# A 2-D DFT between two layers of a diffusion backbone: order of the two transforms, and half of the frequencies by symmetry

## The edit

The token transform now comes first. It acts on the rows of x as they are, split into high and low parts in five pieces; its matrix holds cosines of frequencies 0 to 128 and sines of 1 to 127, and each of its token rows is multiplied by the inverse norm of that token before the matrix is split. The tokens of the second half lie in reversed order (x, the rotary table and the output are permuted outside). The result has channels on partitions, so no transpose is made; the gain (1 + scale) is put on when it is split, and the shift is added to frequency 0 alone. The channel transform then yields the frequencies 0 to 128 (a group's two cosine and sine halves); the other token frequencies are filled with the same numbers at the mirrored channels, in four copies for each part.

```diff
+        def raise_x(n):
+            src, hi, _ = split_part(n)
+            act.wait_ge(x_blk, 8 + (2, 4, 6, 7, 8)[n])
...
+            act.activation(hi, src, ACT.Copy).then_inc(xs_hi, 1)
+        def scale_lines(tt):
+            act.wait_ge(token_scale, tt + 1)
+            act.activation(dft_hi[:, tt, 0:T], dft[:, tt, 0:T], ACT.Copy, scale=rstd[:, tt, 1:2]).then_inc(pos_hi, 1)
...
+        def raise_y(q):
+            act.wait_ge(y_mm, q + 1)
+            for n, (dst, src) in enumerate(y_moves(q, h_hi)):
...
+                act.activation(dst, src, ACT.Copy).then_inc(yhi_ready, 1)
...
             if q == 1:
-                for b in range(4):
-                    normed(q, 1, b)
+                lower_lines(1)
+                lower_x(2)
+                lower_x(3)
+                lower_x(4)
...
+        def lower_z(q):
...
+            for i in range(4):
+                kt = 4 * q + i
+                dve.wait_ge(zhi_ready, 4 * q + i // 2 * 2 + 2)
+                nc.vector.scalar_tensor_tensor(z_lo[:, slot, i, :, 1:P], lines_split(kt), a_col[:, 3, kt:kt + 1],
+                                               z_hi[:, slot, i, :, 1:P].bitcast(F32), ALU.mult, ALU.subtract).then_inc(z_ready, 1)
...
+            step(nc.vector.tensor_tensor(ends[:, :, :], sums, a_col[:, 3, kts].unsqueeze(2).to_broadcast([P, 4, 2]), ALU.mult))
+            step(nc.vector.scalar_tensor_tensor(ends[:, :, 0], mod_col[:, 96 + 4 * q:100 + 4 * q], float(T), ends[:, :, 0], ALU.mult,
+                                                ALU.add))
+            step(nc.vector.tensor_copy(ends_hi, ends[:, :, :]))
+            nc.vector.tensor_tensor(ends_lo, ends[:, :, :], ends_hi.bitcast(F32), ALU.subtract).then_inc(z_ready, 1)
+        def lower_y(q):
+            for n, ((dst, src), (hi, _)) in enumerate(zip(y_moves(q, h_lo), y_moves(q, h_hi))):
...
+                nc.vector.tensor_tensor(dst, src, hi.bitcast(F32), ALU.subtract).then_inc(y_ready, 1)
...
         for l in range(2):
             if l == 1:
...
+                lower_z(0)
+                lower_z(1)
+                split_lo(first)
+                split_lo(first + 1)
+                ada_step(8, 0)
+                lower_z(2)
+                lower_y(0)
+                lower_z(3)
+                lower_y(1)
+                split_lo(first + 2)
+                split_lo(first + 3)
+                ada_step(8, 1)
+                lower_y(2)
+                lower_y(3)
+                ada_step(8, 2)
...
+                def along_tokens(q, tt):
+                    pe.wait_ge(pos_lo, tt + 1)
+                    pe.wait_ge(xs_lo, (q // 2 + 1, (3, 3, 4, 5)[q])[tt])
+                    for i in range(4):
+                        kt = 4 * q + i
+                        ins = three(lines_of(kt), token_part(tt, 0, kt), token_part(tt, 1, kt), dft_hi[:, tt, 0:T], dft_lo[:, tt, 0:T],
+                                    tt == 0 and i % 2 == 0, tt == 1)
...
+                def along_channels(q):
+                    pe.wait_ge(z_ready, 5 * q + 5)
...
+                    for a in range(2):
+                        for part in range(2):
+                            at = T + P * (2 * a + part)
+                            cols, to = ((slice(0, P + 2), slice(0, P + 2)), (slice(P + 2, T + 2), slice(0, P)))[part]
+                            for k in range(2):
+                                ins = three(mixed(q)[:, a, :, to], dft_hi[:, k, at:at + P], dft_lo[:, k, at:at + P],
+                                            lines_hi[:, :, k, cols], lines_lo[:, :, k, cols], part == 0 and k == 0, part == 1 and k == 1)
                     ins.then_inc(y_mm, 1)
...
+                along_tokens(0, 0)
+                pe.wait_ge(mod_ready, COLS[7] + 1)
+                along_tokens(1, 0)
                 pe.wait_ge(x_blk, 8 + 6)
                 turn_row(6, range(2), 0)
+                pe.wait_ge(x_blk, 8 + 8)
+                turn_row(6, range(2, 4), 0)
+                along_tokens(0, 1)
+                along_tokens(1, 1)
+                pe.wait_ge(row_ready, row_full(6))
+                along_tokens(2, 0)
+                along_tokens(2, 1)
...
+                along_channels(0)
+                pe.wait_ge(z_ready, 10)
+                along_tokens(3, 0)
+                along_tokens(3, 1)
+                for i in range(1, 4):
+                    along_channels(i)
...
+                        if b == 0 and k % 4 == 0:
+                            pe.wait_ge(y_ready, k + 4)
                         for tt in range(2):
                             block_unit(2, 2 * b + tt, k)
```

More of the change, by code:

```diff
@@ L65 @@
 FIRST_ON_VECTOR = (2, 5, 8, 11, 14)
+LINE_BANK = (4, 6, 2, 6)
+MIX_BANK = (0, 4, 2, 6)
 def step_slices(l):
@@ L216, in norm_count @@
 def norm_count(q, tt, b):
-    return (0, 7, 15)[q] + 4 * tt + b + 1 - (q in BLOCKED and tt == 1 and b > 1)
+    return 7 * (q // 2) + 4 * tt + b + 1 - (tt == 1 and b > 1)
 def hT_count(q, i):
-    return 16 * q + 2 * i + 2 - (q // 2 + 1 if q in BLOCKED else 1)
+    return 16 * (q // 2) + 2 * i + 2 - (q // 2 + 1)
 def row_count(v, b):
@@ L236 @@
 V_C, V_CC, V_MIX, V_MLP = 0, 16, 32, 64
+TOKENS = np.concatenate([np.arange(P), np.arange(T - 1, P - 1, -1)])
 N_MISC = 96
@@ L284, in layer_block @@
     eps_col = sb("eps_col", [P, 2])
+    ends_of = sb("ends_of", [P, 2, 4, 2])
     assert base[0] <= nc.sbuf_usable_end, base[0]
@@ L328, in layer_block @@
     u = place("u", [P, FT, T], F32, shared)
[L330 to L334, removed]
+    z_hi = place("z_hi", [P, 2, 4, 2, P + 2], F32R, shared + 35072)
+    z_lo = place("z_lo", [P, 2, 4, 2, P + 2], F32R, shared + 8192)
+    dft = place("dft", [P, 2, 3 * T], F32, shared + 16640)
+    dft_hi = place("dft_hi", [P, 2, 3 * T], F32R, shared + 22784)
+    dft_lo = place("dft_lo", [P, 2, 3 * T], F32R, shared + 28928)
+    x0 = place("x0", [P, 2, D], F32R, shared + 49152)
+    x1 = place("x1", [P, 4, 2, 512], F32R, hh_at + 16384)
     late_hi = place("late_hi", [P, 2, NC], F32R, hh_at)
@@ L453, in layer_block @@
     zhi_ready = sem("zhi_ready")
+    z_padded = sem("z_padded")
+    xs_hi = sem("xs_hi")
+    xs_lo = sem("xs_lo")
+    token_scale = sem("token_scale")
+    pos_hi = sem("pos_hi")
+    pos_lo = sem("pos_lo")
     z_ready = sem("z_ready")
@@ L492, in w_slot, with split_part, lines_of, lines_split @@
         return w_hi[:, s % SPLIT, :], w_lo[:, s % SPLIT, :]
-    def z_bank(g, nt):
-        return ps[:, 2 * (g % 2) + nt, 0:2 * P + 4].rearrange("p (a n) -> p a n", a=2)
+    def split_part(n):
+        if n < 2:
+            cols = slice(1024 * n, 1024 * (n + 1))
+            return x_tm[:, 0, cols], x0[:, 0, cols], x0[:, 1, cols]
+        if n == 2:
+            return x_tm[:, 1, 0:1024].rearrange("p (b c) -> p b c", b=2), x1[:, 0:2, 0, :], x1[:, 0:2, 1, :]
+        return x_tm[:, 1, 512 * (n - 1):512 * n], x1[:, n - 1, 0, :], x1[:, n - 1, 1, :]
+    def lines_of(kt):
+        return ps[:, LINE_BANK[kt // 4] + kt % 4 // 2, (kt % 2) * T:(kt % 2 + 1) * T]
+    def lines_split(kt):
+        return lines_of(kt).rearrange("p (h n) -> p h n", h=2)[:, :, 1:P]
+    def mixed(q):
+        return ps[:, MIX_BANK[q]:MIX_BANK[q] + 2, :].rearrange("p a (g n) -> p a g n", g=2)
+    def y_moves(q, part):
+        src = mixed(q)
+        dst = part[:, 4 * q:4 * q + 4, :].rearrange("p (g a) t -> p a g t", a=2)
+        return ((dst[:, :, :, 0:P], src[:, :, :, 0:P]), (dst[:, 0, :, P:T], src[:, 1, :, 1:P + 1]),
+                (dst[:, 1, :, P:T], src[:, 0, :, 1:P + 1]), (dst[0:1, :, :, P:T], src[0:1, :, :, 1:P + 1]))
     def turned_bank(m):
@@ L579, in _ @@
                 if b == 5:
-                    sp.wait_ge(xT_ready, 16 * l + 8)
+                    sp.wait_ge(xT_ready, 8 * l + 8)
                     load_bias((4, 9)[l])
@@ L949, in modulate @@
         def modulate(q, i, bank, shift, gained):
-            act.wait_ge(xT_ready, 8 * q + i + 1)
+            act.wait_ge(xT_ready, 4 * q + i + 1)
             if i == 0:
                 act.wait_ge(a_ready, gained)
-            if 8 * q + i >= 4:
-                act.wait_ge(hl_ready, 8 * q + i - 3)
+            if 4 * q + i >= 4:
+                act.wait_ge(hl_ready, 4 * q + i - 3)
             for k in range(2):
@@ L970, in scaled, with raise_z @@
                 act.activation(y_rows[:, tt, cols], y_rows[:, tt, cols], ACT.Copy, scale=rstd[:, tt, 1:2]).then_inc(fin_act, 1)
+        def raise_x(n):
+            src, hi, _ = split_part(n)
+            act.wait_ge(x_blk, 8 + (2, 4, 6, 7, 8)[n])
+            if n >= 2:
+                act.wait_ge(slice_done, 2 * P_DOWN[0] - QKV + (120 if n == 2 else 128))
+            act.activation(hi, src, ACT.Copy).then_inc(xs_hi, 1)
+        def scale_lines(tt):
+            act.wait_ge(token_scale, tt + 1)
+            act.activation(dft_hi[:, tt, 0:T], dft[:, tt, 0:T], ACT.Copy, scale=rstd[:, tt, 1:2]).then_inc(pos_hi, 1)
+        def raise_z(q):
+            if q >= 2:
+                act.wait_ge(y_mm, q - 1)
+            for i in range(4):
```

(160 more changed lines are left out.)

## The computation

```python
h = rms_norm(x, norm_mix_g[1]) * (1 + sc1) + sh1          # sh1, sc1: from c @ ada_w[1]
hg = h.reshape(b, n, 8, 256)                              # 8 groups of 256 channels
y = jnp.fft.fftn(hg, axes=(1, 3), norm="ortho").real      # over 256 tokens and 256 channels
x = x + g1 * (y.reshape(b, n, 2048) @ fourier_w_o)        # "the projection" below
x = x + g2 * (square(relu((rms_norm(x, norm_mlp_g[1]) * (1 + sc2) + sh2) @ w1[1])) @ w2[1])
```

## The kernel as it stood

| | |
|---|---|
| median of 3 runs | 2028.52 us (2027.25 to 2031.09) |
| span of the profiled execution | 2029.5 us |
| TensorE (PE) busy | 1987.3 us, 98% of the span |
| VectorE (DVE) busy | 1377.8 us, 68% |
| ScalarE (ACT) busy | 969.6 us, 48% |
| DMA | 542.81 MB, mean 267 GB/s |

### Profiler output for the unedited kernel

One profiled execution on the slowest core, in us unless ns is written; L12 is line 12 of the kernel. 1 busy time (PEld: TensorE's weight loads), 2 busy tenths in 40 slices (PEclk: granted clock), 3 DMA queues, 4 the chain that ended last, 5 costly groups with the idle time before them and its releaser, 6 DMA issues.

```text
span 2029.5 us, 25333 instructions
## 1 busy us (share of the span) xinstructions
PE 1987.3 (98%) x10364; PEld 1623.1 (80%) x10364; DVE 1377.8 (68%) x1403; ACT 969.6 (48%) x1266; POOL 111.3 (5%) x196
## 2 busy tenths in 40 slices
PE   6999989999999999999999999999999999999998
PEld 4677756678888888888888787788888888888886
DVE  3667998769867787777578768876666455545546
ACT  6433565455544455444444343554455455444444
POOL 1111011100000000000000000000000000000000
PEclk9999999999999999999999999999999999999999
DMA  9998768849989898788578639777776565555653
GB/s 359 344 378 327 270 253 301 334 155 326 354 284 355 308 368 336 274 312 315 201 282 345 240 127 329 270 261 252 258 250 228 187 208 189 197 194 189 217 195 124
DMA packets 152262, 542.81 MB, mean 267 GB/s; under 512 B 9393, under 2 KB 10577, under 8 KB 114641
## 3 DMA queue, kind: packets, MB, share of 16 engines
q1 hardware_dynamic: 119312, 335.77, 47.2%
q0 software_dynamic: 31744, 201.34, 26.9%
q10 hardware_dynamic: 1090, 4.09, 0.5%
HBM read 535.91 MB, written 2.10 MB: 265 GB/s over the span
## 4 chain that ended last, share of the span: by engine, by line
PE 88%; DMA 6%; DVE 4%; issue 1%; ACT 1%; POOL 0%; SPq 0%; ACTq 0%; DVEq 0%; POOLq 0%
PE ps L1992 13%; PE ps L1926 11%; PE ps L1929 11%; PE ps L1930 11%; PE ps L1990 11%; PE ps L1993 6%; PE ps L1989 5%; PE ps L1742 4%; PE ps L1743 4%; PE ps L1744 4%; DMA ada_raw<-in_ada_w 2%; PE ps L2151 1%; DMA raw<-in_fourier_w_o 1%; PE ps L1807 1%; PE ps L2098 1%; DVE w_lo L1129 1%
## 5 line engine op out<-in xcount | busy, mean ns | idle before, releaser
L1129 DVE TENSOR_TENSOR w_lo<-raw,w_hi 128x1024 fp32r<-128x1024 f32 x616 | 748.7, 1222 | 497.0 <-ACT w_hi L687 496.8
L687 ACT ACTIVATE w_hi<-raw 128x1024 fp32r<-128x1024 f32 x616 | 649.1, 1059 | 852.2 <-PE ps L1930 345.4
L1992 PE MATMUL ps<-hh,w_hi 128*128 128x512 f32 x1088 | 426.8, 398 | 1.7 <-DVE hh L1552 1.7
L1926 PE MATMUL ps<-w_hi,hh 128*128 128x512 f32 x992 | 386.1, 389 | 0.6 <-DVE w_lo L1129 0.6
L1930 PE MATMUL ps<-w_hi,hh 128*128 128x512 f32 x992 | 385.9, 389 | 0.0
L1929 PE MATMUL ps<-w_lo,hh 128*128 128x512 f32 x992 | 385.9, 389 | 0.0
L1990 PE MATMUL ps<-hh,w_hi 128*128 128x512 f32 x960 | 380.1, 396 | 0.0
L1993 PE MATMUL ps<-hh,w_lo 128*128 128x256 f32 x1088 | 302.8, 278 | 0.0
L1989 PE MATMUL ps<-hh,w_lo 128*128 128x256 f32 x960 | 267.6, 279 | 0.0
L1993 PEld LDWEIGHTS ps<-hh,w_lo 128*128 128x128 f32 x1088 | 205.3, 189 | 40.9
L1926 PEld LDWEIGHTS ps<-w_hi,hh 128*128 128x128 f32 x992 | 186.2, 188 | 40.3 <-DVE w_lo L1129 1.4
(11 more groups left out here) (239 smaller groups left out, 1668.4 us busy)
## 6 DMA issues: line engine op xcount, KB each, us to landing
raw<-in_mlp_w SPq DMA_DIRECT2D x256, 1024.0 KB, 5.3
ada_raw<-in_ada_w POOLq DMA_DIRECT2D x151, 1024.0 KB, 6.0
spare<-in_ada_w POOLq DMA_DIRECT2D x29, 1024.0 KB, 7.0
raw<-in_attn_w_qkv SPq DMA_DIRECT2D x24, 1024.0 KB, 10.5
raw<-in_attn_w_o SPq DMA_DIRECT2D x16, 1024.0 KB, 6.9
raw<-in_fourier_w_o SPq DMA_DIRECT2D x16, 1024.0 KB, 7.2
g_row<-in_ada_w POOLq DMA_DIRECT2D x12, 1024.0 KB, 9.8
g_row<-gate_rows SPq DMA_DIRECT2D x48, 64.0 KB, 5.1
```

Of the source, the lines that this page charges most:

```text
L687: act.activation(w_slot(s)[0], raw[:, piece % RAW, s % 2, :], ACT.Copy).then_inc(hi_ready, 1)
L1129: nc.vector.tensor_tensor(lo, raw[:, s // 2 % RAW, s % 2, :], hi.bitcast(F32), ALU.subtract).then_inc(lo_ready, 1)
L1926: ins = mm(bank_of(tt, nb), h_hi[:, k % KT, tok], hi[:, cols], start=start, stop=False)
L1992: mm(both, w_hi[:, s % SPLIT, w], hh[:, k, :, :], start=(k == 0), stop=False, skip_group_check=True)
```

## Measured

Run time went down by 0.58%.

The changed kernel takes 2017.56 us (median of 4 runs, 2016.67 to 2018.95) beside 2029.24 us for the kernel before (median of 4 runs, one more than on the page before); the ratio is 0.9942 (95% interval 0.9926 to 0.9957), 11.7 us less. The profiled execution has a span of 2017.2 us, 12.3 us less than before; of the four it is the slowest (2018.95 us), at a mean granted clock of 0.995 where the other three have 0.997.

The account below looks back on a forecast made before the run. The prediction took TensorE to bound the Fourier mix, and TensorE and DMA together the projection. Of 12 us from the earlier buffer-freeing step it left 1 for a later last residual, giving 2017 us, range 2009 to 2024.

Parts of the forecast that it names:

- TensorE would reach the projection some 19 us sooner: Fourier mix: 128 fewer TensorE instructions save 14.5 us; with the wait for the last norm filled, some 19 us sooner.
- The first transform needs no normalised rows, and its first 24 matmuls fit in the wait for the last norm: Start of the Fourier mix: normalised rows no longer stand between the last norm (1171.91) and the first matmul.
- The modulation step that frees a buffer would end near 1199.5, 12 us sooner: VectorE, next MLP's modulation weights: 24.5 us of work in order plus some 3 us of waits up to that step's end.
- From there the projection goes at the pace of its DMA and TensorE gives back about 8 us: Projection behind the Fourier mix: loads set its pace, so TensorE loses about 8 us of its lead in waits.
- One microsecond was left for a later last residual: Last residual: expected to come later, so 1 us was taken off the 12 us gain.
- The way to a slower kernel, VectorE trailing by 15 us more: Four-piece stores and small dependent sums delay VectorE 15 us more, loads queue up: about 2034 us; chance of slower 0.04.

## Review

### Why the prediction was right

Main cause: TensorE comes to the projection about 20 us sooner and then has to wait for split weights, because the modulation steps that stand in VectorE's order ahead of the weight splits, and the loads that these steps wait for, came only 11 to 13 us sooner. The first such step ended 12.8 us sooner, the split that TensorE waited for started 11.0 us sooner (1212.74 beside 1223.77). The projection grew from 89.87 to 98.31 us, and 11.7 us of the lead are left in the time. With two of those steps moved behind the first splits the projection took 92.91 us in the trace. With the loads of the steps cut to an eighth as well (a kernel that leaves the other columns of these weights unloaded and adds old contents of the buffer) it took 88.35 us with 0.3 us of waits, and the kernel 2010.49 us, 19 us less than before.

- **TensorE would reach the projection some 19 us sooner.** It did by 21.5 us on the clock of the span, and by 20.0 us from the end of the layer before (47.4 us from 1169.18 to 1216.62 before, 27.4 us from 1167.71 to 1195.13 after). The 192 matmuls left come about 0.121 us apart, 23.2 us beside 320 x 0.113 = 36.2 us: 13.0 us from instructions, where 14.5 was said. Of the other 7 us the rows of the kernel before show 2.49 us of wait ahead of the channel transform, 1.46 us ahead of the projection, and some 1.2 us in twelve matmuls 0.22 us apart instead of 0.12, in stretches at a granted clock of 0.84 and 0.88; the rest is not traced.
- **The first transform needs no normalised rows, and its first 24 matmuls fit in the wait for the last norm.** They ran from 1167.71 to 1170.58, right behind the layer before, and the wait of 2.49 us that stood ahead of the first transform is gone.
- **The modulation step that frees a buffer would end near 1199.5, 12 us sooner.** It ended at 1198.56, 12.8 us sooner; 1.5 us of that is the last norm, which came sooner in this execution (1170.44 beside 1171.91). The sum went over VectorE's own instructions in its order, and it held: from that norm to the end of the step it took 28.1 us where 27.5 was said. A split of four lines with its small sums took 2.25 us (1177.11 to 1179.36; said: 2.1), a split of a result 2.06 us (said: 2.3).
- **From there the projection goes at the pace of its DMA and TensorE gives back about 8 us.** It gave back 8.4 us, so the size was right; the reason was right in part. It is one wait of 7.88 us, at a DMA share of 0.51 and 0.70, and the stretch at half clock (0.51) behind it. The weights of the awaited split had been there since 1199.22; the split stood in VectorE's order behind two modulation steps, and these waited for loads that a step before them had to make room for (5.36 us for the last one). The prediction did not name that order, and it took the pace for the DMA's alone. With these two steps moved behind the first splits the trace shows four waits, 4.0 us in all, the longest at a DMA share of 1.02, and a projection 5.4 us shorter; but the median moved by 0.9 us only, within the spread. What the loads do is shown under that order: cut to an eighth they left 0.3 us of waits, and the kernel took 2010.49 us instead of 2016.71. That the length of a step counts as well is not shown: with the steps cut to a quarter and full loads the kernel took 2011.48 us, but the projection was only 1.6 us shorter, with 2.9 us of waits.
- **One microsecond was left for a later last residual.** It was not later: its last addition starts 1.15 us behind the last matmul of the layer before in both kernels, so there was nothing to this term. That 11 us were left all the same is luck: behind the first step stand eight pieces of result splits (4.02 us, where the kernel before came to its next step after 1.9 us) that the sum did not reach, and the next step came 10.8 us sooner, not 12.8.
- **The way to a slower kernel, VectorE trailing by 15 us more.** It did not: it took 0.6 us more than the sum of the prediction up to the step in question, and the four-piece splits of results cost less than said.

What stays open: how the 8.4 us divide between the order of the steps and the loads, since the trace gives 5.4 us to the order and the medians 0.9; whether the stretch at half clock stood in the other executions too; and whether TensorE's lead was wholly spare. 48 matmuls more ahead of the projection cost 5.9 us there, 0.8 us at its end in the trace, but 3.5 us between medians.

### What to carry to other kernels

A stage that gets shorter hands its lead to the next stage only as far as the next stage's split weights come sooner too; so besides the instructions saved, find the step that frees the first buffer of the next stage, add up its engine's work in order to that step and to the first weight split behind it, and take the smaller of the two leads. Here these were 20 us and 11 to 13 us, and the time moved by 11.7 us. When such a wait is found, removing it by order alone may move a part of it: here 4.0 us of 7.9 came back as waits further on, the longest at a DMA share of 1.02. So look whether the share behind the wait is already 1.

### What the runs showed of the hardware

After the wait of 7.88 us TensorE's granted clock was 0.51 from 1214 to 1220, the lower of its two levels (1.2 GHz), and matmuls of 512 columns started 0.43 us apart instead of 0.23; with 14 of them in that stretch this is about 14 x 0.2 = 2.8 us on top of the wait. The prediction had no term for it. The Trainium skill, "TensorE: Matmul & The Clock Gate", section "What's actually happening", names 1.2 GHz for an idle array and 2.4 GHz for a busy one; the trace agrees (0.51 behind the idle stretch, 1.00 before it and from 1220 on).

With the DMA share at 1.02 to 1.04 the core moved 371 to 414 GB/s in stretches of 6 us. The Trainium skill, "HBM Reference", section "Specifications (TRN2)", gives a share of about 358 GB/s for a core whose neighbour streams too and about 425 GB/s for one alone; the program ran on one core, and the highest of these stretches lie near the second figure.
